# mLSTM gates: the chunk maximum as a bias column of ScalarE's exponentials instead of two VectorE subtractions

## What was changed

VectorE no longer subtracts. It writes two small columns, `-G` and `-2 G + LNEPS` (4 values a partition each, one for every chunk), into a new tile `ncol`. ScalarE's two large exponentials read F[1] and F[0] directly and take the column of the chunk as their bias; since a bias is one value for each partition, each of the two instructions of 512 columns becomes four of 128 columns. Two waits are new: ScalarE waits, ahead of writing F[3], for the key multiply of the block before; VectorE waits, ahead of writing F[0], for ScalarE's last exponential of the block before.

```diff
+    ncol = [sb("ncol%d" % i, [128, 8]) for i in range(2)]
...
         def p_me(l, g, b):
             table(AF.Exp)
             e.wait_ge(*S.mlg.at(l, b))
-            e.activation(out=F[3], in_=F[3], func=AF.Exp).then_inc(*S.mle.up(l, b))
+            if b > 0:
+                e.wait_ge(*R.empty(("mk_", l, b - 1, 1)))
+            for c in range(4):
+                done = S.mle.up(l, b) if c == 3 else A.up()
+                e.activation(out=F[3][:, cc(c)], in_=F[1][:, cc(c)], func=AF.Exp, bias=ncol[b % 2][:, c:c + 1]).then_inc(*done)
             e.activation(out=rcol[b % 2][:], in_=rcol[b % 2][:], func=AF.Exp).then_inc(*A.up())
-            e.activation(out=EMT[b % 2], in_=EMT[b % 2], func=AF.Exp, scale=2.0, bias=lneps[:, 0:1]).then_inc(*S.mlr.up(l, b))
+            for c in range(4):
+                done = S.mlr.up(l, b) if c == 3 else A.up()
+                e.activation(out=EMT[b % 2][:, cc(c)], in_=F[0][:, cc(c)], func=AF.Exp, scale=2.0, bias=ncol[b % 2][:, 4 + c:5 + c]).then_inc(*done)
...
         (p_mi, VectorE)
             e.wait_ge(*S.mlf.at(l, b))
             if b >= 2:
                 e.wait_ge(*S.eDd.at(l, b - 2))
+            if b > 0:
+                e.wait_ge(*S.mlr.at(l, b - 1))
...
-            gb = AP(G5, 1, [[5, 128], [1, 4], [0, 128]])
-            tt(c4(F[3]), c4(F[1]), gb, ALU.subtract).then_inc(*V.up())
-            tt(c4(EMT[b % 2]), c4(F[0]), gb, ALU.subtract).then_inc(*V.up())
+            ts1(ncol[b % 2][:, 0:4], G5[:, 1:5], -1.0, ALU.mult).then_inc(*V.up())
+            ts1(ncol[b % 2][:, 4:8], G5[:, 1:5], -2.0, ALU.mult, LNEPS, ALU.add).then_inc(*V.up())
```

## The computation

```python
def step(carry, inp):
    c, n, m = carry
    qi, ki, vi, ii, fi = inp                 # one chunk of 128 tokens
    b = jnp.cumsum(fi, axis=-1)
    a = b + m[..., None]
    dlog = jnp.where(causal, b[..., :, None] - b[..., None, :] + ii[..., None, :], NEG_INF)
    mt = jnp.maximum(a, jnp.max(dlog, axis=-1))
    w_intra = jnp.exp(dlog - mt[..., None])
    w_state = jnp.exp(a - mt)
    s = jnp.einsum('bhld,bhmd->bhlm', qi, ki) * w_intra
    num = (jnp.einsum('bhlm,bhme->bhle', s, vi)
           + w_state[..., None] * jnp.einsum('bhed,bhld->bhle', c, qi))
    den = jnp.sum(s, axis=-1) + w_state * jnp.einsum('bhd,bhld->bhl', n, qi)
    h = num / jnp.maximum(jnp.abs(den), jnp.exp(-mt))[..., None]
    ...
```

## Baseline

| | |
|---|---|
| time, median of 3 runs | 992.04 us (990.3 to 994.74) |
| profiled execution: its time, its span on the slowest core (core 5) | 994.59 us, 993.0 us |
| spans of the 8 cores | 984.0 to 993.0 us |
| PE, DVE, ACT, POOL busy over the span | 80%, 67%, 47%, 12% |
| the stretch 210 to 250 us (mLSTM block 1, layer 0): PE, DVE, ACT busy | 32.62, 32.35, 17.96 of 40 us |
| the stretch 250 to 287 us (block 2): PE, DVE, ACT busy | 32.03, 32.41, 23.15 of 37 us |
| the stretch 287 to 323 us (block 3): PE, DVE, ACT busy | 29.09, 30.54, 17.46 of 36 us |
| the stretch 735 to 775 us (layer 1): PE, DVE, ACT busy | 33.50, 36.20, 20.12 of 40 us |
| mean granted TensorE clock in 250 to 287 us | 0.95 of full speed |
| chain of work that ended last, by engine | PE 49%, DVE 20%, DMA 15%, issue 9%, ACT 5% |

### Its profile

The page is one execution under the profiler, slowest core; times in us unless marked ns, Lnnn a source line. Parts: engine busy times, 40 slices in busy tenths (PEclk is TensorE's granted clock), DMA queues, the critical chain, the costliest instruction groups (busy, mean ns, idle before and its releaser), DMA issues.

```text
span 993.0 us, 19665 instructions; the slowest of 8 cores (984.0 to 993.0 us)
## 1 busy us (share of the span) xinstructions
PE 795.7 (80%) x6972; PEld 399.9 (40%) x6972; DVE 669.7 (67%) x1378; ACT 464.7 (47%) x740; POOL 116.5 (12%) x165
## 2 busy tenths in 40 slices
PE   1679696868879788669999897786887888967895
PEld 0335362434435433214445454343443443322453
DVE  1678868768898775415673789776989767553376
ACT  3245533533555567633243143463454656763232
POOL 1001000054210101101010000005411011010000
PEclk9989898878999999869999897798998989998898
DMA  9965228200010549998996275200001074994285
GB/s 206 268 201 65 85 72 165 46 9 2 1 23 2 135 143 94 169 251 120 349 204 199 87 132 104 42 5 10 2 1 23 2 186 102 121 212 170 86 254 173
DMA packets 86895, 112.11 MB, mean 113 GB/s; under 512 B 10192, under 2 KB 57488, under 8 KB 85776
## 3 DMA queue, kind: packets, MB, share of 16 engines
q1 hardware_dynamic: 56544, 72.67, 25.5%
q0 software_dynamic: 30256, 38.18, 23.6%
HBM read 105.32 MB, written 26.91 MB: 133 GB/s over the span
## 4 chain that ended last, share of the span: by engine, by line
PE 49%; DVE 20%; DMA 15%; issue 9%; ACT 5%; DVEq 1%; SPq 0%; POOL 0%; ACTq 0%; POOLq 0%
PE ps L747 21%; PE ps L1131 10%; DMA o_smlc<-s_wch 6%; DMA s_F<-cv 6%; DVE s_wch L1666 5%; PE ps L753 4%; DVE s_F L1666 3%; PE ps L777 2%; DMA s_wch<-w_in 2%; DMA s_hnT<-xT 1%; ACT L1316 1%; DVE s_ET L1666 1%; DVE s_mix L1674 1%; PE ps L879 1%; DVE s_wch L2258 1%
## 5 line engine op out<-in xcount | busy, mean ns | idle before, releaser
L747 PE MATMUL ps<-s_hnT,s_wch 128*128 128x512 bf16 x1536 | 386.3, 406 | 24.9 <-DVE s_hnT L1674 13.8
L747 PEld LDWEIGHTS ps<-s_hnT,s_wch 128*128 128x128 bf16 x1536 | 150.1, 103 | 222.4 <-issue 82.6
L1316 ACT ACT_TABLE_LOAD x81 | 103.9, 1283 | 2.5 <-PEq L361 1.1
L1666 DVE TENSOR_TENSOR s_F<-ps,s_F 128x512 f32<-128x512 f32 x72 | 46.4, 685 | 77.6 <-ACT s_F L1564 40.6
L1131 PE MATMUL ps<-s_mix,s_wch 128*128 128x512 bf16 x336 | 84.2, 382 | 3.3 <-ACT s_vr L1321 1.8
L753 PE MATMUL ps<-s_wch,s_hnT 128*128 128x260 bf16 (+1 forms) x512 | 65.7, 282 | 10.9 <-DVE s_wch L1666 5.5
L753 PEld LDWEIGHTS ps<-s_wch,s_hnT 128*128 128x128 bf16 x512 | 49.9, 101 | 24.8 <-issue 14.7
L1321 ACT ACTIVATE s_vr<-ps 128x260 bf16<-128x260 f32 (+1 forms) x48 | 29.4, 623 | 64.6 <-PE ps L753 54.4
L1321 ACT ACTIVATE s_F<-ps 128x512 f32<-128x512 f32 (+1 forms) x64 | 36.6, 600 | 38.9 <-PE ps L1067 21.3
L1666 DVE TENSOR_TENSOR s_ET<-ps,s_kf 128x512 bf16<-128x512 f32 x64 | 41.1, 683 | 16.6 <-PE ps L879 15.3
L1131 PEld LDWEIGHTS ps<-s_mix,s_wch 128*128 128x128 bf16 x336 | 32.7, 98 | 44.2 <-issue 6.3
(11 more groups left out here) (343 smaller groups left out, 1347.2 us busy)
## 6 DMA issues: line engine op xcount, KB each, us to landing
s_wch<-w_in POOLq DMA_DIRECT2D x12, 1024.0 KB, 12.1
s_F<-c_rope SPq DMA_DIRECT2D x7, 1024.0 KB, 9.1
s_xb<-xT SPq DMA_DIRECT2D x3, 2048.0 KB, 21.8
s_hnT<-xT SPq DMA_DIRECT2D x2, 2048.0 KB, 16.4
s_xb<-ck POOLq DMA_DIRECT2D x8, 512.0 KB, 5.5
s_F<-cv POOLq DMA_DIRECT2D x8, 512.0 KB, 27.6
s_mix<-cv POOLq DMA_DIRECT2D x8, 512.0 KB, 22.4
s_wch<-w_out POOLq DMA_DIRECT2D x4, 1024.0 KB, 32.1
```

Source lines behind the costliest of these rows:

```text
L747: ins = e.matmul(ps[:, :], lhsT=wb[:, kt, c0:c0 + 128], rhs=hnT[:, kt, ts(b)], start=(kt == 0), stop=(kt == 7))
L1316: e.preload_act_table_set(home)
L1666: return e.tensor_tensor(out=out, in0=a, in1=b, op=op)
```

## Forecast, written ahead of the run

VectorE was taken as the mLSTM's fullest engine (32.4 of 37 us in block 2), its gates on the path. Gain 6.4 less 1.8 less about 1 gives 3.6 us: 988.5 us, range 983.5 to 993.

## Measured

Change in run time: -0.86%.

The changed kernel took 983.46 us, the median of 14 runs (978.65 to 989.67), against 991.78 us for the kernel before beside it (14 runs). The ratio is 0.9914, with a 95% interval of 0.9889 to 0.9939: 8.5 us faster (0.86%), between 6 and 11 us. In some executions the cores of one die ran at a lower clock and took some per cent longer; they are left out of every ratio, but not of the medians. The forecast was 988.5 us, a gain of 3.6 us; the measured time lies at the lower edge of its range, 983.5 us, and just outside it.

A forecast was written before the change was run, and what follows sets the result against it.

The forecast's parts named there:

- VectorE saves 1.07 us in a block: mLSTM gates on VectorE: two subtractions of 1.22 us go, two 4-column instructions cost about 0.15 us; mask reached about 1.07 us earlier.
- It lies on the path, as TensorE waits for the masks: mLSTM gates: they lie on the path; TensorE stands idle until VectorE masks the scores, 10.6 us in three waits.
- Six of eight blocks count, 6.4 us at most: Both layers' mLSTM: block 0 of each is left out, as VectorE soon idled there; six blocks at 1.07 us, 6.4 us.
- The slack of 1.35 us ahead of the keys is overrun, and 0.3 us a block is lost in six blocks, 1.8 us in all: F[3] to VectorE's keys: earlier VectorE and later ScalarE take 1.7 of 1.35 us slack, losing some 0.3 us a block, 1.8 us.
- ScalarE's longer exponentials in block 0: Block 0 of each layer: left out of the count, as VectorE ran into idle time soon after; no size given.
- The prediction's case for a slower kernel: All eight blocks: longer exponentials hold keys, state update and next evacuations, 1.2 us and more each; about 997 us; slower 0.09.
- TensorE can take over only part, about 1 us less: mLSTM: TensorE, at 32.0 of 37 us in block 2, takes over only part of the remaining gain; about 1 us off.
- the two deductions: Taken off the 6.4 us gain: 1.8 us for the overrun slack before the keys and about 1 us for TensorE.

## Afterwards

### Why the forecast gain was too small

The main cause of the measured gain is that VectorE, rid of the two subtractions, reached the masks of the scores about 1.07 us earlier in blocks 2 and 3 of each layer and 1.5 us earlier in block 1; TensorE stood waiting for these masks, and almost nothing of it was lost again. From block 1's gates to behind block 3's the kernel took 114.4 us before and 110.8 us after in layer 0, and 157.5 and 153.9 us in layer 1: 7.2 us of the 8.5 us (0.86%) that it gained. A kernel with VectorE's side alone (the subtractions gone, each large exponential still one instruction of 512 columns) showed the gain of the whole change: 0.9894 of the time of the kernel before (0.9874 in an earlier job), the whole change beside it 0.9901. A kernel with ScalarE's side alone (the subtractions kept, each exponential in four pieces) showed none of it: 986.22 us against 987.74 us before, and TensorE's longest wait for the masks was still 5.4 us.

- *VectorE saves 1.07 us in a block.* Right for the block that was looked at. Two subtractions held it for 1.22 us (258.07 to 259.29); the two columns hold it for 0.15 us (258.18 to 258.33).
- *It lies on the path, as TensorE waits for the masks.* Right. The longest such wait fell from 5.4 to 4.4 us in every layer in which VectorE's subtractions were gone, and stayed 5.4 us with ScalarE's side alone and in a layer that was left unchanged.
- *Six of eight blocks count, 6.4 us at most.* The count held roughly and the bound did not, for block 1 gave more than 1.07 us: from its gates to block 2's it took 36.6 us before and 34.8 us after, and 35.9 and 34.4 us in layer 1. The kernel before shows why in its timeline of VectorE, block 1 of layer 0:

```profile
220.37 1.82 DVE L1666 TENSOR_TENSOR s_F<-s_F,s_gcol 128x512 f32<-128x512 f32 x2
222.12 0.57 DVE L1666 TENSOR_TENSOR s_rcol<-s_gcol 128x4 f32<-128x4 f32 x1
```

and of GpSimd at that time:

```profile
220.38 1.26 POOL L2336 TENSOR_TENSOR s_mix<-s_mix 128x256 f32<-128x256 f32 x1
221.79 0.88 POOL L2331 TENSOR_TENSOR s_mix<-s_rs 128x256 f32<-128x256 f32 x1
```

  The same pair of subtractions took 1.29 us in block 2, where GpSimd stood still, and 1.82 us here, where it worked; the small one behind it took 0.57 us instead of 0.15. Lined up instruction by instruction, VectorE gained 1.5 us in this block by the time it reached the masks (median of the cores). The prediction priced every block by block 2. The Trainium skill's page SBUF — State Buffer (Who interferes with whom) says that a VectorE instruction with two inputs in SBUF contends with a GpSimd instruction that reads SBUF; the trace agrees (1.82 against 1.29 us), though no run here took GpSimd's work away.

- *The slack of 1.35 us ahead of the keys is overrun, and 0.3 us a block is lost in six blocks, 1.8 us in all.* Wrong, and this is the step that failed first. The slack is the time between the end of the exponential that multiplies the keys (F[3]) and the start of the keys on VectorE. The prediction moved VectorE forward by 1.07 us, let ScalarE start when it did, and set both against the slack. The runs took the two apart. With VectorE's side alone the slack in block 2 stayed (1.35 us before, 1.28 and 1.32 us in two profiles), so ScalarE's start moves forward with VectorE's. With ScalarE's side alone it was 0.65 us, with both 0.70 and 0.81 us: it shrank by ScalarE's own 0.65 us or so and by nothing else, and was not overrun. The chain behind this is in the timelines: ScalarE's work ahead of the exponentials waits for TensorE's matmuls, which stand right behind TensorE's wait for the masks. So the step was worth 0 us and not 1.8 in these six blocks. Even with eight pieces of 64 columns, where the keys did wait for ScalarE, the stretch of the gates stayed 110.8 and 154.0 us.
- *ScalarE's longer exponentials in block 0.* The prediction counted neither a gain nor a loss there. In layer 1 this held (40.8 us from block 0's gates to block 1's, before and after). In layer 0 it was two effects that nearly cancelled: 46.2 us before, 44.9 and 45.1 us with VectorE's side alone, 47.0 us with ScalarE's side alone, 45.9 and 45.8 us with both, and 47.6 us with eight pieces. A small copy of ScalarE stands right behind the exponentials there, and TensorE waited 0.8 to 1.2 us for it, 0.2 us at most with VectorE's side alone and up to 2.7 us with eight pieces. This is the price of ScalarE's side, about 1 us in one block of eight. The prediction's case for a slower kernel, that the exponentials hold ScalarE's next copies, is true of this one block.
- *TensorE can take over only part, about 1 us less.* It has no ground in TensorE's busy share: 32.0 of 37 us in block 2 said nothing of the 4 us for which it stood idle ahead of the masks. A part was held back in some blocks, and by the traces this goes with TensorE's clock and not with its busy share: in layer 0 from block 2 to block 3 the median core gained 0.2 us in one profile of the changed kernel and 1.1 us in the other, and the 1 us was missing where the matmuls behind the wait ran at half clock to the last (see the last section). The sum's 1 us as such is shown by no run.
- *What the gain meets later.* The prediction had no term for it, and none was needed. The first pair of profiles misleads here: one instruction of VectorE came 7.1 us earlier after the change (424.6 for 431.7 us, median core), and the next, behind the loads of the cached values, only 0.2 us earlier (at 439 us), as if layer 0's gain were given back. But the distance between these two varies from execution to execution: 8.5 us before, 9.4 and 8.5 us in two profiles of the changed kernel, 4.5 and 4.6 us with one layer changed. With layer 0 alone changed the kernel was 4.0 us faster (0.9943 to 0.9977), with layer 1 alone 6.0 us (0.9916 to 0.9963).

Without the two deductions the prediction's own 6.4 us would have stood, and with block 1 at 1.5 us in both layers 7.3 us; that is inside the interval. Whether the last 1 us of the median is more than scatter is not settled.

### What to carry to other kernels

Here, work taken from the engine that another one stood waiting for reached the end almost whole; the busy share of the waiting engine was no reason to discount it, its idle time just ahead of that point told more. Before a slack between two engines is spent, ask what each of them waits for: if both hang on a third that moves with the gain, the slack shrinks only by the added work. Then ask in every block what stands right behind the work that got longer: in seven blocks it had room, in one a small copy behind it held TensorE. Price an instruction in every place where it stands, since the same one can be dearer beside GpSimd's work.

### What the runs showed of the hardware

After the wait for the masks in block 2, TensorE's eight matmuls of 512 columns often ran at half the clock, and with the shorter wait less often. Timelines of TensorE, first of the kernel before (core 5), then of the changed kernel on core 3 and on core 5:

```profile
260.29 0.58 PE L946 MATMUL ps<-s_F,s_kb 128*128 128x512 bf16 x1 [4.06 <-DVE s_ET L1666]
260.67 3.20 PE L747 MATMUL ps<-s_hnT,s_wch 128*128 128x512 bf16 x8
```

```profile
259.34 0.59 PE L947 MATMUL ps<-s_F,s_kb 128*128 128x512 bf16 x1 [3.00 <-DVE s_ET L1673]
259.72 3.62 PE L748 MATMUL ps<-s_hnT,s_wch 128*128 128x512 bf16 x8
```

```profile
261.27 0.38 PE L947 MATMUL ps<-s_F,s_kb 128*128 128x512 bf16 x1 [3.00 <-DVE s_ET L1673]
261.48 1.89 PE L748 MATMUL ps<-s_hnT,s_wch 128*128 128x512 bf16 x8
```

The granted clock was 0.50 (1.2 GHz) from 260.2 to 263.2 us before and from 259.6 to 262.6 us on core 3 after, and 1.00 (2.4 GHz) from 261.3 to 263.3 us on core 5 after. Behind the wait of 4.06 us these matmuls took more than 3 us in all 16 cases of the kernel before (8 cores, two layers); behind the wait of 3.00 us they took 1.89 us in 12 of the 32 cases of the changed kernel's two profiled executions. In 8 of these 32 cases they took the full 3.62 us, and there the time from block 2's gates to block 3's was 37.9 to 38.1 us; in the other 24 it was 37.0 to 37.1 us, whether they took 1.89 or 3.3 us.
